# Adding the expert rows of the two prompt tiles onto the residual with accumulating DMA transfers

## The chip, the cores and the metric

The kernel runs on one core of one Trainium2 chip. The metric is device time in microseconds (us) for one execution. A core has five engines that matter here: PE (TensorE, matmuls), DVE (VectorE), ACT (ScalarE), POOL (GpSimd) and SP (SyncE, which here only issues transfers), and 16 DMA engines that all DMA queues of the core share.

## The reference

One decoder step over 256 prompt tokens and 8 sequences of 4 sample tokens, 288 tokens of 2048 float32 values. Only the last part matters for this change:

```
x = x + concat(conv_out, pool_out) @ w_out          # the residual after the mixer
h = rmsnorm(x, g_ffn)
gates = top-1 group of 4, then top-2 of its 8 experts, softmax weights times the group's probability
for e in 32 experts:  y += gates[:, e] * ((silu(h @ w_gate[e]) * (h @ w_up[e])) @ w_down[e])
x = x + y
return x * rsqrt(mean(x * x) + eps) * g_final       # for every token
```

Each token has exactly two experts, so `y` is the sum of two rows per token. An expert has 12 MB of weights (gate, up and down, 4 MB each), so the loop over 32 experts reads some 400 MB.

## The kernel before

Experts are handled in pairs, with up to 64 tokens (rows) for each. PE multiplies the rows of an expert by its gate and up weights (line 839), ACT and DVE form silu(gate) * up (lines 1127 and 1495), PE transposes that (line 908) and multiplies it by the down weights (line 915). ACT and DVE scale the two halves of the result by the gate weight into `ysb`, and POOL scatters its rows with an indirect DMA (line 1658) into a DRAM scratch tensor, `yexp_dram` (`expert_rows` in the profile). There a token has four half rows of 1024 values next to each other: the two halves of its first expert's row, then the two of its second's. A line of the tensor seen as `by_token` is a token, and its 4096 values are the first expert's row (c = 0) and the second's (c = 1).

The last expert, 31, isn't scattered. A block of zeros is scattered in its place, early in the loop (line 1685, counted by `zero_out`), and its result goes from PSUM into the SBUF tile `ylast` (ACT, lines 1135 and 1137). PE then brings it into token order with one-hot matrices (line 970, eight results of 128x512, four for each prompt tile, counted by `part_mm`).

The weights live in a ring of four slots of 32 KB per partition, filled by SP in program order. For expert 31 these are its gate chunks, its up chunks and then its down weights in two halves (line 535 calling `down_half`, the transfer stands at line 459), each half 2 MB with 16 KB for each partition. PE's line 915 works for expert 31 column by column: eight matmuls need the first half only, the other 24 begin with some that need the second half (lines 921 to 930).

Behind those weights SP issues, in this order: the four loads of expert rows for the two prompt tiles (line 558, t = tile, c = first or second expert, 1 MB each in runs of 8 KB), once PE has read half of expert 31's gate and up weights, whose slots they overwrite; the rows of the sample tokens (line 563, eight loads of 64 KB in runs of 2 KB); the broadcast of `g_final` (lines 564 and 566). Transfers of SP run on DMA queue q1, those of POOL on q0, those of ACT on q10.

The residual of the prompt tiles is put into natural column order by ACT (line 1117, `residual_in_order`, tile `x1n` in ring slot 0, counted by `x1n_ready`).

The tail then runs on DVE in a written order: for tile 0, first expert's rows plus residual (line 1535), plus second expert's rows (line 1539, signals `first_sum`); for tile 1, line 1535; the four additions of expert 31's part for tile 0 (line 1464, `add_part(0)`); line 1539 for tile 1; `mean_square(0)` (lines 1468 and 1469), which waits for ACT's sums of squares of tile 0 (line 1162); `add_part(1)`; the inverse root and the gain for tile 0 (line 1476); `mean_square(1)`; the inverse root for tile 1 and the sample rows; their gains (lines 1551 and 1476) and the output transfers.

All engines have a branch for overflow blocks (`n_over > 0`), on which nothing runs with these inputs.

Of the kernel before, what the change touches and what calls it, by code (L numbers as in the profile page):

```python
# [6 lines left out]
ALU = mybir.AluOpType  # L7
# [4 lines left out]
P = 128  # L12
D = 2048
# [5 lines left out]
T0 = (0, 128, 256)  # L19
# [12 lines left out]
NE, NG, EG = 32, 4, 8  # L32
# [8 lines left out]
OVP = (2 * NTOK // CAP + 1) // 2  # L41
PAIRS = NE // 2
# [46 lines left out]
class Chain:  # L89
# [10 lines left out]
    def link(self, ins):  # L100

        self.step(ins)
        self.engine.wait_ge(self.sem, self.base + self.n)
# [11 lines left out]
def hybrid_decoder_step(nc, x_prompt, x_sample, state_conv, state_pool, g_mix, w_in, w_dw, b_dw, ln_g, ln_b,  # L115
# [3 lines left out]
    with ctx:  # L119
        def sb(name, shape, dt=F32):  # L120
            return ctx.enter_context(nc.sbuf_tensor(name, shape, dt))

        def sem(name):
            return ctx.enter_context(nc.semaphore(name))


        yexp_dram = nc.dram_tensor("expert_rows", [NTOK * 4, D // 2], F32).ap()
# [31 lines left out]
        rs = sb("rs", [P, TT])  # L159
# [53 lines left out]
        def words(t, off, n, parts=P):  # L213
            return t[0:parts, off:off + n]

        def dyn(t, off, n, parts=P):
            return t[0:parts, bass.DynSlice(off, n)]
# [33 lines left out]
        yg = ring[:, 1:3, 0:2 * D].rearrange("p t (c d) -> p t c d", c=2)  # L251
        yq = words(arena, SLOT + 2 * D, 2 * QC).rearrange("p (c d) -> p c d", c=2)
        gfin = words(arena, SLOT + 2 * D + 2 * QC, D)
        gfq = words(arena, SLOT + 3 * D + 2 * QC, QC)
        same_token = earlier
        x1n = words(arena, 0, 2 * D).rearrange("p (t d) -> p t d", t=2)
# [38 lines left out]
        y_out = [sem(f"y_out{s}") for s in range(2)]  # L295
# [11 lines left out]
        waited = sem("waited")  # L307
        zero_ready = sem("zero_ready")
        zero_out = sem("zero_out")
        yg_in = [[sem(f"yg_in{t}{c}") for c in range(2)] for t in range(2)]  # L310
        yq_in = [sem(f"yq_in{c}") for c in range(2)]
        act_over = sem("act_over")
        rest_zero = sem("rest_zero")
        x1n_ready = sem("x1n_ready")
# [26 lines left out]
        gu_used = sem("gu_used")  # L341
# [61 lines left out]
        first_sum = sem("first_sum")  # L403
# [6 lines left out]
        win = w_in[0].rearrange("(k p) c -> p k c", p=P)  # L410
        wout = w_out[0].rearrange("(k p) c -> p k c", p=P)
        wpool = w_pool[0].rearrange("g (a p) d -> p (g a) d", p=P)
        wgate = w_gate[0].rearrange("e (p k) f -> p e k f", p=P)
        wup = w_up[0].rearrange("e (p k) f -> p e k f", p=P)
        wdown = w_down[0].rearrange("e (h p j) d -> p e h j d", h=2, j=2)
# [5 lines left out]
        def _(sp):  # L421
# [101 lines left out]
            for e in (NE - 2, NE - 1):  # L523
                m = e % 4
# [13 lines left out]
            with sp.If(n_over > 0):  # L538
                sp.wait_ge(x1n_ready, 2)
                with sp.Fori(0, OVP) as j:  # L540
# [7 lines left out]
                    for s in range(2):  # L548
                        sp.wait_ge(y_out[s], 16 * (PAIRS + j) + 16 - 16 * s)
                        sp.sem_inc(scattered, 1)  # L550
            by_token = yexp_dram.rearrange("(t c) d -> t (c d)", c=4)
            sp.wait_ge(zero_out, 16)
            for s in range(2):
                sp.wait_ge(y_out[s], 16 * (PAIRS - s))
            sp.wait_ge(gu_used, 4 * (NE - 1) + 2)
            for t in range(2):
                for c in range(2):
                    sp.dma_start(yg[:, t, c, :], by_token[T0[t]:T0[t] + P, c * D:(c + 1) * D]).then_inc(yg_in[t][c], 16)
            sp.wait_ge(gu_used, 4 * NE)
            for c in range(2):  # L560
                for q in range(4):
                    d0 = c * D + q * QC
# [425 lines left out]
        def _(act):  # L988
# [166 lines left out]
            def root(n, a, b):  # L1155
                act.wait_ge(act_in, 5 + n)
                act.activation(sq[:, a:b], va[:, a:b], ACT.Sqrt).then_inc(sqrt_done, 1)

            for t in range(2):
                for c, to in ((0, ss), (1, ssp)):  # L1160
                    act.wait_ge(part_added, 4 * t + 4 if c else 4 * t + 3)
                    act.activation(yg[:, t, 1, c * (D // 2):(c + 1) * (D // 2)], yg[:, t, 0, c * (D // 2):(c + 1) * (D // 2)],
                                   ACT.Square, accum_out=to[:, t:t + 1]).then_inc(act_chain, 1)
                if t == 0:
                    root(0, 0, 1)
# [10 lines left out]
        def _(dve):  # L1176
            ch = Chain(dve, dve_chain)
            link = ch.link
# [46 lines left out]
            with dve.Fori(0, 4) as g:  # L1225
# [6 lines left out]
                for w in range(W):  # L1232
                    for cc in range(2):
# [4 lines left out]
                        else:  # L1238
                            dve.wait_ge(conv_chain, PERC * g + 2 * w + cc - 1)
                            ins = dve.scalar_tensor_tensor(out=(fin if w == W - 1 else dst), in0=src, scalar=wdw[:, cc, w:w + 1],  # L1240
                                                           in1=dst, op0=ALU.mult, op1=ALU.add)
# [57 lines left out]
            for t in range(TT):  # L1299
                ch.step(dve.scalar_tensor_tensor(out=lg[0:TS[t], t, :], in0=ps[6][0:TS[t], t * NR:(t + 1) * NR], scalar=rs[0:TS[t], t:t + 1],  # L1300
                                                 in1=bias[0:TS[t], :], op0=ALU.mult, op1=ALU.add))
# [35 lines left out]
            for e in range(2):  # L1337
                for t in range(TT):
# [4 lines left out]
                                          in0=r4c[:, :, :, None].to_broadcast([P, TT, NG, EG]), scalar=-BIG,  # L1343
                                          in1=lg[:, :, NG:NR].rearrange("p t (g e) -> p t g e", g=NG), op0=ALU.mult, op1=ALU.add))
# [3 lines left out]
                                          scalar=-2 * BIG, in1=sel[:, :, :].rearrange("p t e -> p (t e)"), op0=ALU.mult, op1=ALU.add))  # L1348
# [7 lines left out]
            def one_hot(m):  # L1356

                dve.tensor_scalar(slot[:, :, :], slot[:, :, :], float(-P), None, ALU.add).then_inc(key_ready, 1)
                dve.wait_ge(key_ready, m)
                for c, dst in ((0, hot0), (1, hot)):  # L1360
                    dve.tensor_tensor(dst, slots, slot[:, c, :][:, :, None].to_broadcast([P, TT, P]), ALU.is_equal).then_inc(hot_chain, 1)  # L1361
                dve.wait_ge(hot_chain, 3 * m - 1)
                dve.tensor_tensor(hot, hot, hot0, ALU.add).then_inc(hot_chain, 1)
                dve.wait_ge(hot_chain, 3 * m)
                dve.tensor_tensor(hot, hot, rs[:, :, None].to_broadcast([P, TT, P]), ALU.mult).then_inc(hot_ready, 1)

            def inputs(m, b):

                dve.wait_ge(xgT_mm, 4 * m + b + 1)
                dve.tensor_tensor(xgT[:, 4 * b:4 * b + 4, :], ps[SELB[b]][:, :].rearrange("p (k s) -> p k s", k=4),  # L1370
                                  gfp[:, 4 * b:4 * b + 4, None].to_broadcast([P, 4, P]), ALU.mult).then_inc(xgT_ready, 1)
# [83 lines left out]
                link(dve.memset(ssb[:, :], 0.0))  # L1455

            def add_part(t):
                dve.wait_ge(first_sum, t + 1)
                for m in range(2):
                    for h in range(2):  # L1460
                        n = 4 * t + 2 * m + h
                        seg = yg[:, t, 0, 1024 * h + 512 * m:1024 * h + 512 * (m + 1)]
                        dve.wait_ge(part_mm, n + 1)
                        dve.tensor_tensor(seg, seg, ps[PARTB[t][2 * m + h]][:, :], ALU.add).then_inc(part_added, 1)  # L1464

# [7 lines left out]
                rsqrt(va[:, a:b], sq[:, a:b], rs[:, a:b], tn[:, a:b], 4 + n)  # L1473

            def gain(t, d0, d1):
                dve.scalar_tensor_tensor(out=yg[:, t, 0, d0:d1], in0=yg[:, t, 0, d0:d1], scalar=rs[:, t:t + 1], in1=gfin[:, d0:d1],  # L1476
                                         op0=ALU.mult, op1=ALU.mult).then_inc(out_ready, 1)

            def last_one_hot():
# [44 lines left out]
            with dve.If(n_over > 0):  # L1524
                with dve.Fori(0, OVP) as j:
                    for b in range(4):
                        inputs(PAIRS + j, b)
                    one_hot(PAIRS + j + 1)
                    pair(PAIRS + j, ahead=False)
                dve.wait_ge(x1n_ready, 4)  # L1530

            for t in range(2):
                dve.wait_ge(yg_in[t][0], 16)
                dve.wait_ge(x1n_ready, t + 1)
                link(dve.tensor_tensor(yg[:, t, 0, :], yg[:, t, 0, :], x1n[:, t, :], ALU.add))
                if t == 1:
                    add_part(0)
                dve.wait_ge(yg_in[t][1], 16)
                dve.tensor_tensor(yg[:, t, 0, :], yg[:, t, 0, :], yg[:, t, 1, :], ALU.add).then_inc(first_sum, 1)
            mean_square(0).then_inc(act_in, 1)  # L1540
            add_part(1)
            inverse_root(0, 0, 1)
            dve.wait_ge(gfin_in, 16 * 5)
# [14 lines left out]
        def _(pool):  # L1558
            ch = Chain(pool, pool_chain)
            link = ch.link  # L1560
# [100 lines left out]
            def scatter(i, last=False, over=False):  # L1661

                for s in range(2):
                    n = 2 * i + s
                    if last and s == 1:
                        pool.sem_inc(ysb_free[s], 1)
                        pool.sem_inc(dcur_ready, 1)
                        break
                    if not (isinstance(i, int) and i == 0):
                        pool.wait_ge(y_out[s], 16 * i - 16 * (s if over else 0))  # L1670
                    pool.sem_inc(ysb_free[s], 1)
                    if isinstance(i, int) and i == 0:
                        pool.wait_ge(dst_ready, 2)
                    pool.tensor_copy(cur_d[:, s:s + 1], dyn(dst_i, n, 1)).then_inc(dcur_ready, 1)  # L1674
                    pool.wait_ge(dcur_ready, n + 1)
                    pool.wait_ge(y0_ready, n + 1)
                    pool.wait_ge(y1_ready, n + 1)
                    pool.sem_inc(waited, 1)
                    scatter_rows(ysb[:, s, :], cur_d[:, s:s + 1], y_out[s])
# [11 lines left out]
            with pool.If(n_over > 0):  # L1691
                with pool.Fori(0, OVP) as j:
                    scatter(PAIRS + j, over=True)


# [23 lines left out]
```

## Time and profile before

| | |
|---|---|
| median of 3 runs | 1326.02 us (1325.19 to 1326.32) |
| the profiled execution | 1325.73 us, span 1323.9 us |
| mean granted TensorE clock | 0.985 |
| busy: PE, DVE, ACT, POOL | 1240.6, 350.8, 119.9, 134.1 us |
| DMA queue q1 (SP) | 71808 packets, 455.36 MB, 83.9% of 16 engines' span |
| DMA queue q0 (POOL) | 5392 packets, 7.87 MB, 2.0% |

The span runs from the first to the last instruction of the profiled execution. Its time is 1.8 us more than the span. A DMA share of 100% means that all 16 DMA engines were busy; packets of one engine can overlap in the records, so a share can be somewhat over 100%. The number of the packets' bytes and their share of a window give the time of one packet on its engine.

### The profile page before, as it was taken

The page shows a single profiled execution, that of the slowest core. Times are in us where ns is not written, and L with a number is a line of the kernel's source. Part 1 is how long each engine was busy: PE and PEld are TensorE (multiplying, and loading weights), DVE is VectorE, ACT ScalarE, POOL GpSimd, SP SyncE. Part 2 cuts the span into 40 slices and gives each one's busy share as a digit, 9 for nine tenths or more (in the row PEclk, how much of TensorE's full clock was granted, in tenths as well). Part 3 has the DMA queues.
Part 4 walks back from the last instruction along what each step waited for, and adds up shares of the span by engine and source line. Part 5 has one row for each costly group of instructions (what it writes and reads, how often), then busy time and mean ns, then how long its engine had stood idle before and what let it go on. Part 6 is the DMA issues. An engine that isn't in the chain of part 4 may idle for free.

```text
span 1323.9 us, 15403 instructions
## 1 busy us (share of the span) xinstructions
PE 1240.6 (94%) x6286; PEld 686.6 (52%) x6286; DVE 350.8 (26%) x715; ACT 119.9 (9%) x242; POOL 134.1 (10%) x183
## 2 busy tenths in 40 slices
PE   9999999999999999988999999999999989989974
PEld 7777777777755445434443444434444544434421
DVE  5699974001342111120101011020101111010206
ACT  3100014000310000000000000000000000000022
POOL 6111394000000100000000000000000000000000
PEclk9999999999999999999999999999999999999998
DMA  9344424664579999999999999999999999999997
GB/s 289 136 151 149 142 96 147 248 254 159 210 281 416 409 429 426 427 430 430 427 430 431 430 430 425 429 429 428 430 429 433 428 430 427 428 428 427 424 422 264
DMA packets 77807, 465.26 MB, mean 351 GB/s; under 512 B 7263, under 2 KB 49375, under 8 KB 52243
## 3 DMA queue, kind: packets, MB, share of 16 engines
q1 hardware_dynamic: 71808, 455.36, 83.9%
q0 software_dynamic: 5392, 7.87, 2.0%
q10 hardware_dynamic: 571, 1.53, 0.3%
q8 instruction: 26, 0.43, 0.1%
q14 instruction: 10, 0.08, 0.0%
HBM read 457.20 MB, written 20.80 MB: 361 GB/s over the span
## 4 chain that ended last, share of the span: by engine, by line
PE 55%; DMA 42%; DVE 1%; ACT 0%; issue 0%; DVEq 0%; POOL 0%; SPq 0%; POOLq 0%
DMA arena<-in_w_up_dram 30%; PE bank L839 21%; PE bank L648 21%; DMA arena<-in_w_gate_dram 10%; PE bank L831 4%; PE bank L915 4%; DMA arena<-expert_rows 1%; PE bank L612 1%; PE bank L727 1%; DMA arena<-in_w_out_dram 1%; PE bank L596 1%; PE bank L745 0%; DVE arena L1464 0%; DVE arena L1476 0%; PE bank L581 0%
## 5 line engine op out<-in xcount | busy, mean ns | idle before, releaser
L839 PE MATMUL bank<-arena,xT 128*64 128x512 f32 x2040 | 456.5, 606 | 44.7 <-DMA arena<-in_w_up_dram 35.8
L839 PEld LDWEIGHTS bank<-arena,xT 128*64 128x64 f32 x2040 | 149.7, 140 | 348.9 <-issue 287.8
L648 PE MATMUL bank<-arena 128*128 128x288 f32 x1152 | 283.9, 408 | 0.0
L648 PEld LDWEIGHTS bank<-arena 128*128 128x128 f32 x1152 | 219.1, 191 | 63.5 <-issue 3.2
L915 PE MATMUL bank<-arena,aT 128*64 128x512 f32 x1024 | 228.7, 599 | 17.8 <-ACT aT L1129 15.2
L831 PEld LDWEIGHTS bank<-x1w,x1r 128*128 128x128 f32 x1536 | 173.9, 192 | 26.3 <-issue 25.2
L831 PE MATMUL bank<-x1w,x1r 128*128 128x128 f32 x1536 | 180.0, 277 | 0.9 <-ACT x1r L1094 0.9
L915 PEld LDWEIGHTS bank<-arena,aT 128*64 128x64 f32 x1024 | 72.5, 137 | 153.5 <-issue 138.7
L1495 DVE TENSOR_TENSOR a_sb<-sl_sb,bank 128x256 f32<-128x256 f32 x32 | 19.5, 608 | 476.0 <-ACT sl_sb L1127 476.0
L1658 POOL DMA_INDIRECT expert_rows<-ysb,cur_d x31 | 30.2, 973 | 836.7 <-DVE ysb L1515 809.9
L1240 DVE SCALAR_TENSOR_TENSOR arena<-arena,wdw 128x256 f32<-128x256 f32 x240 | 104.4, 514 | 0.1
L1515 DVE TENSOR_SCALAR ysb<-bank,wslot 128x512 f32<-128x512 f32 x31 | 23.3, 751 | 257.6 <-PE bank L915 257.6
L1370 DVE TENSOR_TENSOR xT<-bank,gfp 128x512 f32<-128x512 f32 x64 | 42.7, 685 | 52.3 <-PE bank L831 52.3
L1127 ACT ACTIVATE sl_sb<-bank 128x256 f32<-128x256 f32 x32 | 12.3, 383 | 456.5 <-PE bank L839 456.5
L1140 ACT ACTIVATE ysb<-bank,wslot 128x512 f32<-128x512 f32 x31 | 21.3, 687 | 231.8 <-PE bank L915 222.2
L1286 DVE TENSOR_TENSOR xT<-bank,xT 128x288 f32<-128x288 f32 x16 | 7.3, 458 | 126.6 <-PE bank L648 108.4
L1641 POOL TENSOR_TENSOR arena<-arena 128x844 f32<-128x844 f32 (+3 forms) x10 | 34.5, 3453 | 6.1 <-ACT arena L1041 5.4
L1129 ACT COPY aT<-bank 128x256 f32<-128x256 f32 x32 | 11.9, 372 | 162.4 <-PE bank L908 162.4
L1674 POOL COPY cur_d<-dst_i 128x1 int32 (+1 forms) x31 | 6.3, 202 | 187.0 <-DVE dst_i L1443 187.0
L1627 POOL TENSOR_TENSOR ysb<-arena,wdw 128x992 f32<-128x992 f32 x8 | 17.1, 2152 | 0.3
L1361 DVE TENSOR_TENSOR x1w<-dealt,slot 128x384 f32<-128x384 f32 x32 | 16.4, 555 | 0.6
L1089 ACT ACTIVATE ysb<-xT 128x576 f32<-128x576 f32 (+1 forms) x9 | 5.7, 629 | 119.3 <-DVE xT L1286 119.3
(283 smaller groups left out, 446.5 us busy)
## 6 DMA issues: line engine op xcount, KB each, us to landing
arena<-in_w_down_dram SPq DMA_DIRECT2D x27, 4096.0 KB, 29.9
arena<-in_w_up_dram SPq DMA_DIRECT2D x41, 2048.0 KB, 20.7
arena<-in_w_gate_dram SPq DMA_DIRECT2D x19, 4096.0 KB, 26.7
arena<-in_w_gate_dram SPq DMA_DIRECT2D x16, 2048.0 KB, 20.5
arena<-in_w_up_dram SPq DMA_DIRECT2D x7, 4096.0 KB, 26.9
arena<-in_w_in_dram SPq DMA_DIRECT2D x11, 2048.0 KB, 8.1
arena<-in_w_gate_dram SPq DMA_DIRECT2D x19, 1024.0 KB, 9.7
arena<-in_w_out_dram SPq DMA_DIRECT2D x8, 2048.0 KB, 8.6
```

The lines of the kernel that those rows point to most:

```text
L648: last = pe.matmul(ps[bank][:, 0:NTOK], wsl[a][:, k, cc * P:(cc + 1) * P], rhs[:, k, :], start=(n == 0), stop=(n == KT - 1))
L831: last = pe.matmul(ps[SELB[b]][:, (k % 4) * P:(k % 4 + 1) * P], x1r[:, t, k * P:(k + 1) * P], hot[:, t, :], start=(t == 0), stop=(t == TT ...
L839: mm = pe.matmul(ps[4 + s][BLK * h:BLK * (h + 1), :], xgT[:, k, BLK * s:BLK * (s + 1)], w[:, :, 256 * h:256 * (h + 1)], start=(k == 0), st ...
L915: mm = pe.matmul(ps[2 + col][BLK * h:BLK * (h + 1), :], aT[:, j * P + BLK * half:j * P + BLK * (half + 1)], wdn[m][:, q * D + 1024 * h + 5 ...
L1140: act.activation(ysb[:, s, 0:512], ps[2][:, :], ACT.Copy, scale=dyn(wslot, n, 1)).then_inc(y0_ready, 1)
L1240: ins = dve.scalar_tensor_tensor(out=(fin if w == W - 1 else dst), in0=src, scalar=wdw[:, cc, w:w + 1], in1=dst, op0=ALU.mult, op1=ALU.add)
L1370: dve.tensor_tensor(xgT[:, 4 * b:4 * b + 4, :], ps[SELB[b]][:, :].rearrange("p (k s) -> p k s", k=4), gfp[:, 4 * b:4 * b + 4, None].to_bro ...
L1495: dve.tensor_tensor(a_sb[:, :].rearrange("p (j f) -> p f j", j=2), sl_sb[:, :].rearrange("p (f j) -> p f j", j=2), ps[4 + s][:, 256:512].r ...
L1515: dve.tensor_scalar(ysb[:, s, 512:1024], ps[3][:, :], dyn(wslot, n, 1), None, ALU.mult).then_inc(y1_ready, 1)
L1627: pool.tensor_tensor(prod[:, cc, :, :].rearrange("p (s t) w -> p s t w", s=NSEQ), windows, taps, ALU.mult).then_inc(prod_ready, 1)
L1641: link(pool.tensor_tensor(dst[:, :, lo_:ULINE], src[:, :, lo_:ULINE], src[:, :, lo_ - n:ULINE - n], ALU.add))
L1658: pool.indirect_dma_start(out=yexp_dram, out_offset=bass.IndirectOffsetOnAxis(ap=at, axis=0), in_=rows, in_offset=None, bounds_check=4 * N ...
```

## The change

SP's four loads of expert rows and DVE's four additions of 128x2048 are gone. In their place POOL issues four transfers that add 1 MB of `yexp_dram` each onto `x1n` in SBUF (`accum_op=ALU.add`): first c = 0 for both tiles, as soon as the scatters and `x1n` are ready, then c = 1 for each tile once that tile's first has landed. `add_part`, the squares and the gain take `x1n` as their input instead of `yg[:, t, 0, :]`. Because `x1n` is not one of the slots of expert 31's weights, there is no wait for PE (`gu_used`) in front of them. DVE's order is now `add_part(0)`, `mean_square(0)`, `add_part(1)`, and on as before.

```diff
-        yg_in = [[sem(f"yg_in{t}{c}") for c in range(2)] for t in range(2)]
+        summed = [[sem(f"summed{t}{c}") for c in range(2)] for t in range(2)]
...
 # SP
             sp.wait_ge(zero_out, 16)
             for s in range(2):
                 sp.wait_ge(y_out[s], 16 * (PAIRS - s))
-            sp.wait_ge(gu_used, 4 * (NE - 1) + 2)
-            for t in range(2):
-                for c in range(2):
-                    sp.dma_start(yg[:, t, c, :], by_token[T0[t]:T0[t] + P, c * D:(c + 1) * D]).then_inc(yg_in[t][c], 16)
             sp.wait_ge(gu_used, 4 * NE)
...
 # ACT
-                    act.activation(yg[:, t, 1, c * (D // 2):(c + 1) * (D // 2)], yg[:, t, 0, c * (D // 2):(c + 1) * (D // 2)],
+                    act.activation(yg[:, t, 1, c * (D // 2):(c + 1) * (D // 2)], x1n[:, t, c * (D // 2):(c + 1) * (D // 2)],
...
 # DVE
             def add_part(t):
-                dve.wait_ge(first_sum, t + 1)
+                dve.wait_ge(summed[t][1], 16)
...
-                        seg = yg[:, t, 0, 1024 * h + 512 * m:1024 * h + 512 * (m + 1)]
+                        seg = x1n[:, t, 1024 * h + 512 * m:1024 * h + 512 * (m + 1)]
...
-                dve.scalar_tensor_tensor(out=yg[:, t, 0, d0:d1], in0=yg[:, t, 0, d0:d1], scalar=rs[:, t:t + 1], in1=gfin[:, d0:d1],
+                dve.scalar_tensor_tensor(out=yg[:, t, 0, d0:d1], in0=x1n[:, t, d0:d1], scalar=rs[:, t:t + 1], in1=gfin[:, d0:d1],
...
-                dve.wait_ge(x1n_ready, 4)
-
-            for t in range(2):
-                dve.wait_ge(yg_in[t][0], 16)
-                dve.wait_ge(x1n_ready, t + 1)
-                link(dve.tensor_tensor(yg[:, t, 0, :], yg[:, t, 0, :], x1n[:, t, :], ALU.add))
-                if t == 1:
-                    add_part(0)
-                dve.wait_ge(yg_in[t][1], 16)
-                dve.tensor_tensor(yg[:, t, 0, :], yg[:, t, 0, :], yg[:, t, 1, :], ALU.add).then_inc(first_sum, 1)
+
+            add_part(0)
             mean_square(0).then_inc(act_in, 1)
...
 # POOL, behind its last scatter
+            pool.wait_ge(zero_out, 16)
+            for s in range(2):
+                pool.wait_ge(y_out[s], 16 * (PAIRS - s))
+            for c in range(2):
+                for t in range(2):
+                    if c == 0:
+                        pool.wait_ge(x1n_ready, t + 1)
+                    else:
+                        pool.wait_ge(summed[t][0], 16)
+                    pool.dma_start(x1n[:, t, :], by_token[T0[t]:T0[t] + P, c * D:(c + 1) * D], accum_op=ALU.add).then_inc(summed[t][c], 16)
```

The overflow branch of POOL gets waits for its own scatters and for `x1n`, in the place of DVE's.

## Rows read from the trace of the kernel before

**Rows 1.** The page, part 4: shares of the chain that ended last, by engine.

```profile
PE 55%; DMA 42%; DVE 1%; ACT 0%; issue 0%; DVEq 0%; POOL 0%; SPq 0%; POOLq 0%
```

**Rows 2.** The chain of waits at the end: start us, us, what the end waited for.

```profile
1283.28 0.33 SPq L558
...
1284.14 18.55 DMA arena<-expert_rows
...
1302.72 2.30 DVE arena L1535
...
1305.04 2.48 DVE arena L1464 x4
1307.52 2.20 DVE arena L1539
```

**Rows 3.** Timeline of PE, 1290 to 1316: start us, us, instructions, idle time and its releaser.

```profile
1292.05 1.94 PE L915 MATMUL bank<-arena,aT 128*64 128x512 f32 x8 [0.46 <-ACT aT L1129]
1294.61 5.37 PE L915 MATMUL bank<-arena,aT 128*64 128x512 f32 x24 [0.61 <-DMA arena<-in_w_down_dram]
1301.75 3.70 PE L970 MATMUL bank<-lns,wr 64*128 64x512 f32 x16 [1.77 <-issue]
```

**Rows 4.** Timeline of ACT, 1296 to 1324, the squares of tile 0.

```profile
1306.96 1.06 ACT L1162 ACTIVATE arena<-arena 128x1024 f32<-128x1024 f32 x1 [4.73 <-DVE arena L1464]
...
1308.96 0.19 ACT L1162 ACTIVATION_READ_ACCUMULATOR arena<-arena 128x1 f32 x1
```

**Rows 5.** Timeline of DVE, 1296 to 1324.

```profile
1309.91 2.48 DVE L1464 TENSOR_TENSOR arena<-arena,bank 128x512 f32<-128x512 f32 x4
...
1315.35 0.15 DVE L1468 TENSOR_TENSOR va<-ss,ssp 128x1 f32<-128x1 f32 x1
```

**Rows 6.** Timelines of ACT, POOL and SP ahead of the tail.

```profile
1273.17 7.37 ACT L1117 COPY arena<-x1r 128x2048 f32<-128x2048 f32 x2
...
1274.30 0.98 POOL L1658 DMA_INDIRECT expert_rows<-ysb,cur_d  x1 [25.26 <-POOLq L1667]
...
1290.08 3.58 SPq L563 DMA_DIRECT2D arena<-expert_rows  x8
```

**Rows 7.** DMA queues, 1226 to 1227: packets, MB, share of 16 engines.

```profile
q1 hardware_dynamic: 26, 0.43, 100.5%
q0 software_dynamic: 26, 0.00, 1.5%
```

**Rows 8.** DMA queues, 1277 to 1278 (q1 alone), then q0 of 1278 to 1279.

```profile
q1 hardware_dynamic: 62, 0.43, 102.5%
...
q0 software_dynamic: 19, 0.06, 15.2%
```

**Rows 9.** All DMA packets, 1287 to 1294, by size.

```profile
DMA packets 270, 2.90 MB, mean 414 GB/s; under 512 B 30, under 2 KB 30, under 8 KB 30
```

**Rows 10.** All DMA packets, 1295 to 1299; then queue q0 alone, 21 to 22.

```profile
DMA packets 229, 1.67 MB, mean 418 GB/s; under 512 B 25, under 2 KB 25, under 8 KB 25
...
q0 software_dynamic: 53, 0.21, 95.6%
```

**Rows 11.** DMA, 1302 to 1307: packets by size, then queue q1.

```profile
DMA packets 412, 1.28 MB, mean 257 GB/s; under 512 B 110, under 2 KB 110, under 8 KB 305
...
q1 hardware_dynamic: 410, 1.26, 103.6%
```

**Rows 12.** Stages: window, length, busy us of PE, PEld, DVE, ACT, POOL; granted clock, DMA share, GB/s.

```profile
1260.00:1264.00 4.00, 1.31 (x9) 0.76 (x9) 1.37 (x6) 0.76 (x2) 0.00 (x0) 1.00 0.97 406
1264.00:1268.00 4.00, 4.00 (x12) 1.36 (x10) 0.00 (x0) 0.00 (x0) 0.00 (x0) 0.57 1.00 418
```

**Rows 13.** Timeline of PE, the down weights of expert 30 right behind.

```profile
1263.77 8.79 PE L915 MATMUL bank<-arena,aT 128*64 128x512 f32 x32 [1.99 <-DMA arena<-in_w_down_dram]
```

More of the change, by code:

```diff
@@ L412, in hybrid_decoder_step @@
         wpool = w_pool[0].rearrange("g (a p) d -> p (g a) d", p=P)
+        by_token = yexp_dram.rearrange("(t c) d -> t (c d)", c=4)
         wgate = w_gate[0].rearrange("e (p k) f -> p e k f", p=P)
@@ L550, in _ @@
                         sp.sem_inc(scattered, 1)
-            by_token = yexp_dram.rearrange("(t c) d -> t (c d)", c=4)
             sp.wait_ge(zero_out, 16)
@@ L1693, in _ @@
                     scatter(PAIRS + j, over=True)
+                for s in range(2):
+                    pool.wait_ge(y_out[s], 16 * (PAIRS + OVP - s))
+                pool.wait_ge(x1n_ready, 4)
+            pool.wait_ge(zero_out, 16)
+            for s in range(2):
+                pool.wait_ge(y_out[s], 16 * (PAIRS - s))
[6 more added lines that the diff above has]
+                    pool.dma_start(x1n[:, t, :], by_token[T0[t]:T0[t] + P, c * D:(c + 1) * D], accum_op=ALU.add).then_inc(summed[t][c], 16)
 _INS = ["x_prompt", "x_sample", "state_conv", "state_pool", "g_mix", "w_in", "w_dw", "b_dw", "ln_g", "ln_b", "w_pool",
```

## The prediction

> **What bounds the kernel now.** I read the page's chain first. Over the whole span it alternates between PE and DMA [rows 1]: the expert loop needs 12 MB of weights per expert and the DMA engines are full nearly throughout. The change touches none of that loop before about 1283 us, so everything is decided in the last 41 us, and I read the chain of waits there. It leaves PE at 1283, goes through SP's issue of the expert row loads, then through 18.55 us of DMA until 1302.69, and then it stays on DVE: the residual sum of tile 1, the four additions of expert 31's part, the second sum of tile 1, and on [rows 2]. So the loads of expert rows and three of DVE's steps stand on the path. Their other neighbour is PE: the second half of expert 31's down weights releases line 915 at 1294.61, and the 24 matmuls behind it end at 1299.98; after ACT's last copy the one-hot products (line 970) start at 1301.75 [rows 3]. Each is two instructions, 3.70 / 8 = 0.46 us, so the first product would be there for DVE at about 1302.3 (call this X). DVE's additions of it began only at 1305.04 [rows 2]: 2.7 us of slack on PE's side, all that the tail can win at first.
>
> **Part 1: what the removed sums give.** Before, `add_part(1)` began at 1309.91 [rows 5] and everything behind it is unchanged: `mean_square(1)` comes 5.44 us later (1315.35) [rows 5], the end of the span 8.55 us after that. I therefore follow only T, the start of `add_part(1)`. The span becomes 1323.9 + (T - 1309.91), the profiled time 1325.73 + (T - 1309.91), and since that execution was 0.3 us under the median of the runs, the time to be measured is 1326.02 + (T - 1309.91), or T + 16.1.
>
> If the accumulated rows were there in time, DVE would start `add_part(0)` at X. ACT began its first square 1.92 us after DVE's start (1306.96 against 1305.04) and ended its second with the read of the accumulator at 1309.15, 4.1 us after it [rows 2, 4]; then come `mean_square(0)` and `add_part(1)`, with 0.3 us between. That gives T = X + 4.5 = 1306.8, 3.1 us earlier than before. DVE's 4 x 2.3 us of removed sums are not worth 9 us: the two of tile 0 lay beside PE's line 915, the last overlapped ACT's squares. What is late next is ACT's squares, since nothing of DVE's is left to fill that wait.
>
> **Part 2: when the new transfers start.** POOL has nothing behind its last scatter, issued at 1274.30 [rows 6]; SP's issue at 1283.28 also waited for PE [rows 2]. The scatter's first packets are seen just behind 1278: in 1277 to 1278 q1 has 62 packets and q0 no row, in the next microsecond q0 has 19 [rows 8]. So a POOL transfer needs about 3.8 us from its issue to its first packet. SP's issue waits for the scatter to land as well, so it has landed by 1283.2, and I take 1283.0; `x1n` is done at 1273.17 + 7.37 = 1280.54 [rows 6]. POOL issues (t 0, c 0) at about 1283.1 and (t 1, c 0) half a microsecond behind; first packets at 1287. The removed wait for PE gives only 0.2 us. The path from the issue of a c = 1 transfer to its first packet, 3.8 us, comes after its c = 0 has landed, but meanwhile the other tile's c = 0 fills the engines.
>
> **Part 3: what they take from the weights.** This decides. Before, the row loads stood on q1 behind expert 31's down weights; they could not delay them. Now they come on q0, and the two queues take turns packet by packet: in 1226 to 1227 q1 and q0 each had 26 packets [rows 7], although q1's are 16 KB and q0's tiny. One of q1's costs 16 x 1.005 / 26 = 0.62 us on its engine [rows 7]. How many weight packets are left at 1287? The window 1287 to 1294 holds 270 packets less 30 tiny ones, 2.90 MB; with x of 16.4 KB and y of 8.2 KB, x + y = 240 and 2x + y = 354, so x = 114, or 7.1 per engine [rows 9]. Each of these now lets one accumulating packet of cost a pass. The second half of the down weights lands 7.1a later than 1294.6 (the slowest engine may have nine left), and X with it: on PE's side T = 1306.8 + 7.1a. PE's side gains nothing if a is over 0.44 us.
>
> **Part 4: the price of an accumulating packet.** The trace has none, so I bound it. In 1295 to 1299 the data packets were 8 KB each, (229 - 25) of them, and all engines full: a plain one cost 16 x 4 / 204 = 0.315 us [rows 10]. That is the low end: bytes written are the same. A packet that adds must also read the 8 KB it adds to, so its engine reads 16 KB, as for a weight packet of 16 KB: 0.62 us. The high end comes from q0 alone at the start of the kernel, where 53 packets of 4 KB took 95.6% of one microsecond of 16 engines, 0.29 us each [rows 10]; 16 KB read at that pace are 1.15 us. I take 0.62, which is between and rests on the only row of 16 KB packets.
>
> The Trainium skill, "Collectives: The Full Stack", section on the bandwidth ceiling, says of a reduction by the DMA engines that it is half as fast as a copy, since "the add needs two source reads" and not because the addition costs cycles. Scaled from the 8 KB row that rule would give 2 x 0.315 = 0.63 us and the same sum; a rule that the add is free would give the low end. No run shown yet tells which.
>
> **Part 5: when all four have landed.** There are 4 x 8 data packets per engine, 32a. They share the engines with the 7.1 weight packets and with the sample rows (line 563, issued from 1290.08 [rows 6]), 16 data packets of 2 KB per engine. In 1302 to 1307 there were 410 packets for 1.26 MB; 305 - 110 = 195 are of the 2 KB class, and with 105 of 8 KB at about 0.4 us those took (83 - 42) / 195 = 0.2 us each [rows 11]: 3.2 us. Starting from the landing of the second weight half in the trace, 1294.6, which holds the weights' own work and the lag of the slowest engine, all four are in at 1294.6 + 32a + 3.2 = 1297.8 + 32a. For a = 0.62 that is 1317.6. A gap does not add to it: (0, 0) lands at about 1287 + 8 x 1.24 + 1 = 1297.9, (0, 1) can have packets at 1301.8, and (1, 0) keeps the engines busy until about 1301.3. The broadcast of `g_final` is behind, some 4 us of small packets, and is needed 3.2 us after T; I take it as hidden, at up to 1 us if not.
>
> **The sum.** T is the later of 1306.8 + 7.1a and 1297.8 + 32a; from a = 0.36 on the transfers decide. With a = 0.62: 1311.2 and 1317.6. T = 1317.6, 7.7 us later than 1309.91, time 1333.7 us. I forecast 1333.5 us, slower by 0.6%: 3.1 us are won at the additions, 4.4 are lost again by the late weights, and another 6.4 by tile 1's second transfer. For a from 0.45 to 0.85 the formula gives 1328 to 1341.
>
> **PE's clock.** PE now waits for the second half of the down weights some 5 us rather than 0.61. Earlier, after 4 us with PE busy for 1.31, the granted clock was 0.57 for the next 4 us (mostly the lower of its two levels, 1.2 rather than 2.4 GHz) [rows 12], and the 32 matmuls took 8.79 us [rows 13] rather than the 1.94 + 5.37 of expert 31 [rows 3]. That is 1.5 us, hidden under the forecast (PE's side has 6.4 us to spare), but on the path if the transfers are cheap.
>
> **The rivals.**
>
> *The add is free, a = 0.315.* For it: one packet is written per packet, and shares over 100% show that reads and writes of an engine overlap [rows 11]. Against it: engines at 419 GB/s in all have no spare time to read twice. T = 1306.8 + 2.2 = 1309.0, transfers 1307.9, time 1325.1; with the clock's 1.5 us, 1326.6. No change that can be measured.
>
> *The weights are not held back at all (the other side).* If q0's packets came mostly after the weights (the start of an accumulating transfer longer than a scatter's 3.8 us, by some 4 us or more), or the engines served q1's first, the 3.1 us of part 1 would stay whole: T = 1306.8, time 1322.9, faster by 0.23%. It decides where fewer than two of the 7.1 packets let one of q0's pass, and where the transfers, begun at 1291.4, still need no more than 15.4 us with their 32a + 3.2, so a under 0.38. Against it: 26 to 26 packets [rows 7].
>
> *Accumulating rows are slow, a of 0.9 to 1.15.* For it: q0's pace when it was alone [rows 10], and that the last loads of before, without weights beside them, ran at 257 GB/s [rows 11]. T = 1297.8 + 36.8 = 1334.6, time 1350.7; at 0.9 it is 1342.7. Against it: q0's 4 KB rows among weights took 15.2% of 16 us for 15 rows, 0.16 us each [rows 8], which is the pace of q1's.
>
> **How the numbers follow.** Forecast (a 0.45 to 0.85): 0.47. Free add: 0.25, of which 0.20 within 0.2% and 0.05 slower, with the clock. Weights not held back: 0.10, of which 0.08 faster. Slow rows: 0.18. A change of 0.2%, 2.65 us, is about what a measurement of this kernel can tell from none. That makes faster 0.08, same 0.22, slower 0.70. The range of 1324 to 1346 leaves out the fast rival and the slow rival's upper half.
>
> **What would show it.** In the profile of the changed kernel: q0 and q1 packets in equal numbers from 1287 on, and a share of q0 from which a follows directly (0.62 forecast). The wait of PE's line 915 for the down weights 4 to 5 us longer than 0.61. `add_part(0)` starting late, on a transfer and not on PE; `add_part(1)` at about 1317.6 and also released by a DMA. The chain of waits going through accumulating transfers from 1287 to the last 14 us. The prediction is wrong if DVE's additions are released by PE (free add, or weights not held back, told apart by line 915's wait), or if the last transfer lands after about 1325 (slow rows).

## The result and the profile after

The changed kernel takes 1332.88 us (median of 4 runs, 1332.57 to 1335.14), the kernel before 1325.78 us beside it; the ratio is 1.0063, 95% interval 1.0051 to 1.0075 (the quotient of the two medians is 1.0054). It is slower; 1333.5 us was forecast. Its profiled execution took 1332.57 us with a span of 1330.8 us.

The chain of waits of the changed kernel, near its end (start us, us, what the end waited for); it answers to [rows 2]:

```profile
1283.77 14.37 DMA arena<-expert_rows
...
1298.42 0.86 POOL arena L1695
...
1304.77 12.05 DMA arena<-expert_rows
...
1317.45 1.88 DVE arena L1460 x3
```

Line 1695 is the accumulating transfer. DVE's three long steps of [rows 2] are gone from the chain, and 33 us of transfers and their issues stand there. DVE's timeline (start us, us, instructions, idle time before and its releaser), beside [rows 5]:

```profile
1310.60 2.48 DVE L1460 TENSOR_TENSOR arena<-arena,bank 128x512 f32<-128x512 f32 x4 [19.30 <-DMA arena<-expert_rows]
1314.73 0.16 DVE L1464 TENSOR_TENSOR va<-ss,ssp 128x1 f32<-128x1 f32 x1 [1.66 <-ACT arena L1158]
...
1316.85 2.48 DVE L1460 TENSOR_TENSOR arena<-arena,bank 128x512 f32<-128x512 f32 x4 [1.76 <-DMA arena<-expert_rows]
```

T, the start of `add_part(1)`, is 1316.85, and a DMA releases it. Before it was 1309.91: T is 6.94 us later, and the span grew by 6.9 us. So all of the difference lies in front of T.

PE's timeline, beside [rows 3]:

```profile
1292.25 1.94 PE L911 MATMUL bank<-arena,aT 128*64 128x512 f32 x8 [0.46 <-ACT aT L1125]
1300.34 7.79 PE L911 MATMUL bank<-arena,aT 128*64 128x512 f32 x24 [6.15 <-DMA arena<-in_w_down_dram]
1308.26 1.99 PE L966 MATMUL bank<-lns,wr 64*128 64x512 f32 x8
```

The wait for the second half of the down weights is 6.15 us instead of 0.61. The 24 matmuls behind it take 7.79 us instead of 5.37: in the stages view PE's granted clock is 0.50, the lower level, from 1299 to 1304. PE is 6.5 us late at the one-hot products, and still not last: both of DVE's `add_part` are released by a DMA. The margin is small, though. In e3_none below DVE started 1.2 us after the one-hot products and reached T 4.4 us later; by these, PE alone would have allowed T = 1308.26 + 1.2 + 4.4 = 1313.9 here (an estimate), 3 us before the transfers did.

The queues in 1288 to 1289 and, second, q0 in 1299 to 1300 (packets, MB, share of 16 engines):

```profile
q0 software_dynamic: 15, 0.12, 58.9%
q1 hardware_dynamic: 13, 0.21, 50.8%
...
q0 software_dynamic: 24, 0.20, 94.2%
```

15 accumulating packets of 8 KB beside 13 weight packets, and one costs 16 x 0.589 / 15 = 0.628 us, in the second window 16 x 0.942 / 24 = 0.628 us again. The DMA engines moved 252 GB/s at a share of 1.03 from 1299 to 1304, where before they moved 416 from 1294.6 to 1300.

### The profile page after: what moved, and what is told of

Same layout as the page of the kernel before. It is cut to its first block, busy times and chain, and to the rows that moved or that the text cites. A ratio compares the mean times of both kernels' runs of the same rounds, so it can differ in the third digit from the quotient of the medians.

```text
span 1330.8 us, 15398 instructions
## 1 busy us (share of the span) xinstructions
PE 1242.9 (93%) x6286; PEld 686.3 (52%) x6286; DVE 341.9 (26%) x711; ACT 120.0 (9%) x242; POOL 138.0 (10%) x187
## 4 chain that ended last, share of the span: by engine, by line
PE 54%; DMA 43%; DVE 1%; issue 1%; ACT 1%; POOL 0%; DVEq 0%; SPq 0%; POOLq 0%
DMA arena<-in_w_up_dram 28%; PE bank L644 21%; PE bank L835 20%; DMA arena<-in_w_gate_dram 10%; PE bank L911 4%; PE bank L827 3%; DMA arena<-in_w_down_dram 2%; DMA arena<-expert_rows 2%; PE bank L608 1%; PE bank L723 1%; DMA expert_rows<-ysb,cur_d 1%; PE bank L592 1%; PE bank L715 0%; PE bank L741 0%; DVE arena L1472 0%
## 5 line engine op out<-in xcount | busy, mean ns | idle before, releaser
L911 PE MATMUL bank<-arena,aT 128*64 128x512 f32 x1024 | 231.1, 604 | 23.4 <-ACT aT L1125 15.3
L827 PEld LDWEIGHTS bank<-x1w,x1r 128*128 128x128 f32 x1536 | 173.9, 192 | 26.3 <-issue 25.2
```

What stands on the lines that cost most here:

```text
L827: last = pe.matmul(ps[SELB[b]][:, (k % 4) * P:(k % 4 + 1) * P], x1r[:, t, k * P:(k + 1) * P], hot[:, t, :], start=(t == 0), stop=(t == TT ...
L911: mm = pe.matmul(ps[2 + col][BLK * h:BLK * (h + 1), :], aT[:, j * P + BLK * half:j * P + BLK * (half + 1)], wdn[m][:, q * D + 1024 * h + 5 ...
```

## Experiments

For the delay of the weights I use one measure: from the issue of the second half of the last down weights (1261.0 before) to its landing. It was 33.6 us before and 39.1 us with the change. I call the excess over 33.6 the delay; in the five traces without an early q0 transfer (before, e2_late, e3_none, e6_pe_residual, e7_gain_first) the landing took 32.6 to 33.7 us, so a delay is known to about 1 us only. The lead is the time from that issue to the first q0 transfer's issue.

| run | lead | delay | T | median, us | ratio to before (95%) |
|---|---|---|---|---|---|
| changed | 22.6 | 5.5 | 1316.85 | 1332.88 | 1.0063 (1.0051 to 1.0075) |
| e1_plain | 22.4 | 3.7 | 1310.46 | 1330.68 | 1.0040 (1.0028 to 1.0053) |
| e2_late | 33.6 | none | 1320.59 | 1337.22 | 1.0092 (1.0075 to 1.0108) |
| e3_none | | 0.1 | 1307.60 | 1324.20 | 0.9991 (0.9981 to 1.0000) |
| e4_split | 22.7 | 3.7 | 1317.07 | 1334.40 | 1.0069 (1.0052 to 1.0086) |
| e5_apart | 22.6 | 7.1 | 1313.78 | 1331.25 | 1.0051 (1.0036 to 1.0067) |
| e8_plain_again | 18.4 | 5.6 | 1314.57 | 1330.28 (one) | |
| e9_plain_awake | 19.1 | 4.8 | 1315.77 | 1328.88 | 1.0031 (1.0018 to 1.0043) |
| e10_awake | 23.0 | 6.2 | 1317.88 | 1332.49 | 1.0056 (1.0039 to 1.0073) |
| e11_changed_again | 19.9 | 10.2 | 1320.50 | 1333.18 | 1.0059 (1.0042 to 1.0076) |

Lead, delay and T are of each run's profiled execution, the median is of all. The executions reach the weights' issue at different times (1258.5 to 1261.9), so T of two of them is best compared as the distance from the first q0 issue.

**e1_plain: the price of the addition.**

```diff
-pool.dma_start(x1n[:, t, :], by_token[...], accum_op=ALU.add).then_inc(summed[t][c], 16)
+pool.dma_start(x1n[:, t, :], by_token[...]).then_inc(summed[t][c], 16)
```

> The changed kernel, but its four POOL transfers are plain copies onto the residual tile (so the sums of expert rows and residual are left out). Theory (an accumulating packet costs 0.63 us because its engine also reads what it adds to): a plain 8 KB packet of the same queue costs 0.31 to 0.33 us, the second half of the down weights is some 2.8 us later than before the change instead of 5.7, the transfers are in by about 1308, T (start of the last tile's additions of expert 31's part) is 1309.5 to 1312 and the time 1326 to 1328 us. Rival (queue q0 is slow whatever it carries): packets stay at about 0.6 us and the time at 1333 us.

Queue q0 of e1_plain, 1286 to 1287, and PE's and DVE's timelines:

```profile
q0 software_dynamic: 17, 0.14, 33.1%
...
1296.60 5.37 PE L911 MATMUL bank<-arena,aT 128*64 128x512 f32 x24 [1.67 <-DMA arena<-in_w_down_dram]
...
1305.93 2.48 DVE L1460 TENSOR_TENSOR arena<-arena,bank 128x512 f32<-128x512 f32 x4 [13.90 <-PE bank L966]
```

A plain packet costs 16 x 0.331 / 17 = 0.31 us, half of 0.628: the addition doubles it, and the queue is not slow by itself. The profiled execution took 1326.19 us, as expected, but the median of ten is 1330.68: the expected time is missed, and the first trace doesn't show why. Nor does the price of the addition explain most of the loss: the plain copies cost 5.2 us against the kernel before beside them (1325.47), the accumulating ones 7.1. And `add_part(0)` waits for PE here, no longer for a transfer; T is a tie, since the last transfer landed at 1310.44.

**e8_plain_again: the same kernel, a second trace.**

> e1_plain once more, for a second trace: its median (1330.7 us) lay 4.5 us over its profiled execution (1326.2 us). Theory (in most executions PE's clock falls during the longer wait for the down weights, which the first trace did not have): the 24 matmuls behind the wait take 7 to 8 us instead of 5.37, and the time is 1328 to 1332 us. Rival (the transfers' own chain varies): those matmuls take 5.4 us and the last plain transfer lands 15 us or more after its issue instead of 10.8.

PE's, POOL's and DVE's timelines of e8_plain_again:

```profile
1300.04 8.37 PE L911 MATMUL bank<-arena,aT 128*64 128x512 f32 x24 [5.57 <-DMA arena<-in_w_down_dram]
...
1279.22 1.16 POOL L1695 DMA_DIRECT2D arena<-expert_rows  x2 [7.38 <-DMA expert_rows<-ysb,cur_d]
...
1310.16 2.48 DVE L1460 TENSOR_TENSOR arena<-arena,bank 128x512 f32<-128x512 f32 x4 [18.58 <-PE bank L966]
```

The theory's lower clock is there (8.37 us), but it is not the whole: the transfers were issued 18.4 us behind the weights' issue instead of 22.4, and the delay is 5.6 us instead of 3.7. In these two traces that is the missing variable; the other executions left no trace. PE was ahead of its weights (its wait for the up weights of the last expert was 5.25 us, 3.55 in e1_plain), so the scatter went out earlier, so POOL's transfers did, with more weight packets still in q1. With a first q0 packet 4 us after its issue and 0.62 us for each weight packet left, (33.6 - 4 - 18.4) / 0.62 = 18 packets let one pass, 18 x 0.31 = 5.6 us: the measured delay. For e1_plain it is 11.6 packets and 3.6 us against 3.7. The rival is out: the last plain transfer landed about 11 us after its issue, as in e1_plain, and PE releases `add_part(0)`. So here the end is set by PE, whose weights come late and whose clock falls while it waits. That these two make up the 5 us of the medians is argued from two traces.

**e11_changed_again: the changed kernel measured again**, beside e9_plain_awake and e10_awake. No edit.

> The changed kernel itself, beside e9_plain_awake and e10_awake on the same chip. Theory: 1.0055 to 1.007 of the kernel before, T some 33 us after the first accumulating issue, PE's wait for the down weights about 6 us. Rival (the first result depended on the chip): outside 1.005 to 1.0075.

PE's, DVE's and POOL's timelines of e11_changed_again:

```profile
1305.78 7.99 PE L911 MATMUL bank<-arena,aT 128*64 128x512 f32 x24 [7.79 <-DMA arena<-in_w_down_dram]
...
1316.09 2.48 DVE L1460 TENSOR_TENSOR arena<-arena,bank 128x512 f32<-128x512 f32 x4 [22.39 <-PE bank L966]
...
1320.50 2.48 DVE L1460 TENSOR_TENSOR arena<-arena,bank 128x512 f32<-128x512 f32 x4
...
1281.78 1.90 POOL L1695 DMA_DIRECT2D arena<-expert_rows  x2 [7.24 <-DMA expert_rows<-ysb,cur_d]
```

The ratio repeats; the rest of what was expected does not: T is 38.7 us after the first issue, not 33, and PE's wait 7.79 us, not 6. This execution (1336.19 us, the longest of its four) had a lead of 19.9 us: 15.6 packets by the same count, x 0.628 = 9.8 us, measured 10.2. Here `add_part(0)` is released by PE, and T = 1320.50 follows PE, not the transfers. So the changed kernel has two bounds close to each other, and in these two executions it goes with the lead, that is with how far PE was ahead of its weights, which of them decides.

**e4_split: 4 KB rows.**

```diff
-                    pool.dma_start(x1n[:, t, :], by_token[T0[t]:T0[t] + P, c * D:(c + 1) * D], ...
+                    for h in range(2):
+                        d0 = c * D + h * (D // 2)
+                        pool.dma_start(x1n[:, t, h * (D // 2):(h + 1) * (D // 2)], by_token[T0[t]:T0[t] + P, d0:d0 + D // 2], ...
```

> The changed kernel with each accumulating transfer cut into two of 4 KB rows. Theory (queues alternate packet by packet, and an accumulating packet's price goes with its bytes): packets cost about 0.31 us, the second half of the down weights is 2.8 us late instead of 5.7, the sum of the accumulating packets stays 20 us, so T stays at 1316 to 1318 and the time at 1332 to 1334 us. Rival (queues share the engines' time, not turns): PE's wait stays at 6 us. Rival (fixed price per packet): the sum doubles and the time goes to 1350 us.

Queues q1 and q0 of e4_split, 1286 to 1287, and DVE's timeline:

```profile
q1 hardware_dynamic: 17, 0.26, 62.6%
q0 software_dynamic: 19, 0.08, 38.8%
...
1317.07 2.48 DVE L1460 TENSOR_TENSOR arena<-arena,bank 128x512 f32<-128x512 f32 x4 [0.56 <-DMA arena<-expert_rows]
```

One for one again, 16 x 0.388 / 19 = 0.327 us each. The delay is 3.7 us where e5_apart, with the same lead and 8 KB rows, has 7.1 and the changed kernel 5.5; T reads 1317.07, but that is 35.7 us after the first issue, where the changed kernel needs 33.1, and the median of 1334.40 lies a little over the 1332 to 1334 expected; the ratios, 1.0069 and 1.0063, can't be told apart. So PE's weights came earlier, and the end did not. The queues take turns by packets, and the price goes with bytes: a fixed price per packet would have added 20 us. On the turns the trace agrees with the Trainium skill, "DMA: Bandwidth & Descriptors", section "Queues, rings and completion order", where an engine goes round robin over the queue rows "at *packet* granularity"; a packet there is typically 9 to 17 descriptors, and what alternates here is the profile's packets, one row of 4 to 16 KB each. The expected 2.8 us was too low, since I counted nine packets; 3.7 / 0.327 are eleven. The count of e8_plain_again gives 3.6 us here, 6.7 for e10_awake (6.2 measured), 5.3 for e9_plain_awake (4.8) and 7.1 for both e5_apart and the changed kernel. The first of these two has 7.1, the changed kernel only 5.5, at the same lead; that I leave open.

**e2_late: the same transfers behind the weights.**

```diff
+            pool.wait_ge(half31_in[1], 16)
             for c in range(2):
```

> The changed kernel, but POOL issues its accumulating transfers only when the second half of expert 31's down weights has landed (1294.6). Theory (the sum of accumulating packets, 20 us of all engines, sets the end, and the weights they delay do not): PE's wait for the down weights is back at about 0.6 us, the first accumulating packet comes at about 1298.6, T = 1298.6 + 20 + 2 to 3 = 1321 and the time is 1337 us, slower than the change. Rival (the delay of PE is what costs): the time falls to 1330 us or less.

PE's and DVE's timelines of e2_late, then its queues: q1 alone from 1293 to 1294, q0 from 1294 to 1295:

```profile
1291.79 7.09 PE L911 MATMUL bank<-arena,aT 128*64 128x512 f32 x32 [0.46 <-ACT aT L1125]
...
1320.59 2.48 DVE L1460 TENSOR_TENSOR arena<-arena,bank 128x512 f32<-128x512 f32 x4 [0.39 <-DMA arena<-expert_rows]
...
q1 hardware_dynamic: 104, 0.15, 45.4%
...
q0 software_dynamic: 16, 0.13, 118.0%
```

PE doesn't wait for the weights at all, and the kernel is slower still: T is 27.96 us after the first issue. Held behind the weights the transfers cost 12 us, ahead of them 7, so with the price of an addition in them a later place is worse; that the early place costs too is what e1_plain and e8_plain_again show. The expected T of 1321 was met partly by luck: in this execution the weights landed at 1291.9, not 1294.6, and the first q0 packet came 1.7 us after the issue (1292.63), not 4, while T came 26.3 us behind that packet and not 22 to 23.

**e3_none: what the removed sums can give.** The four transfers are left out, DVE waits for `x1n_ready`.

> The changed kernel without its four accumulating transfers (expert rows of the prompt tiles are left out of the sum; DVE waits for the residual copy instead). Theory (what the removed DVE sums can give is bounded by PE's one-hot products and ACT's squares): T = 1306.8, PE sets it, the time is 1322.9 us, 3 us faster than before. Rival (the 9 us of removed DVE sums come off the path): 1317 us or less; rival (another wait is next): 1325 us or more.

PE's and DVE's timelines of e3_none:

```profile
1301.98 3.70 PE L966 MATMUL bank<-lns,wr 64*128 64x512 f32 x16 [2.03 <-issue]
...
1303.19 2.48 DVE L1460 TENSOR_TENSOR arena<-arena,bank 128x512 f32<-128x512 f32 x4 [12.23 <-PE bank L966]
...
1307.60 0.69 DVE L1460 TENSOR_TENSOR arena<-arena,bank 128x512 f32<-128x512 f32 x1
```

PE releases DVE, as the theory has it. T is 13.0 us behind the landing of the weights (1294.6), against 15.3 before: 2.3 us, not 3.1. The median is 1.3 us under before's, and its interval reaches up to no gain. More than that this order of DVE's work does not bring here, even with transfers that cost nothing.

**e5_apart: do the waits between the transfers cost?** The second experts' rows go onto a zeroed tile of their own, `x1m`, so that all four are issued together.

```diff
+            link(pool.memset(x1m, 0.0))
...
-                    pool.dma_start(x1n[:, t, :], ...
+                    pool.dma_start((x1n, x1m)[c][:, t, :], ...
```

> The changed kernel, but the second experts' rows are added onto a zeroed tile of their own, so that all four accumulating transfers are issued together and none waits for another (that tile is left out of the sum). Theory (the engines are full throughout, the serial waits between transfers cost nothing): T stays at 1315 to 1317.5 and the time at 1331.5 to 1334 us. Rival (the chain landing, issue, 4 us to the first packet is on the path): T falls by about 4 us and the time to 1329 us.

DVE's timeline of e5_apart:

```profile
1313.78 2.48 DVE L1462 TENSOR_TENSOR arena<-arena,bank 128x512 f32<-128x512 f32 x4 [0.79 <-DMA arena<-expert_rows]
```

T is 32.7 us after the first issue (1281.12), 33.1 in the changed kernel, while the ratio is 1.0051 against 1.0063, with intervals that overlap. The 4 us of the rival are not in the trace, where 0.4 us are; the medians, 6.0 and 7.1 us over before's, differ by 1.1 us, which their intervals can't tell from nothing.

**e10_awake and e9_plain_awake: PE's clock.** 24 matmuls on constants (12 in e9_plain_awake) in front of PE's wait for the second half of the weights, so that PE has work while it waits.

```diff
+                                if col == 0 and q == 2:
+                                    stay_awake(24)
                                 if col == 0 and q % 2 == 0:
                                     pe.wait_ge(half31_in[q // 2], 16)
```

> The changed kernel, with twenty-four such matmuls in front of the same wait. Theory (the accumulating transfers set the end, PE's lower clock is covered by them): the 24 matmuls behind the wait take 5.4 us instead of 7.8, yet T and the time stay within 1 us of the changed kernel, 1.0055 to 1.007 of the kernel before. Rival (PE's lower clock is part of the loss): 2 us faster, 1.0045 or less.

PE's and DVE's timelines of e10_awake:

```profile
1301.90 5.37 PE L911 MATMUL bank<-arena,aT 128*64 128x512 f32 x24
...
1317.88 2.48 DVE L1462 TENSOR_TENSOR arena<-arena,bank 128x512 f32<-128x512 f32 x4 [2.45 <-DMA arena<-expert_rows]
```

The 24 matmuls are back at 5.37 us and nothing is won: 1.0056 against 1.0059 for the changed kernel beside it. In an execution like this one, with a lead of 23.0 us, the lower clock is covered by the transfers; in e11_changed_again it is not.

> e1_plain, with twelve 128x128 matmuls on constants (their result is unused) put in front of PE's wait for the second half of the last down weights, so that PE works through most of its wait. Theory (PE's clock is what makes e1_plain slow): the median falls from 1330.7 to 1326.5 to 1328 us. Rival (the transfers' chain varies, PE is not the bound): it stays at 1329 to 1332 us.

1328.88 us, 1.0031 (1.0018 to 1.0043) against 1.0040 for e1_plain: the intervals overlap, and the median lies between the two expectations, so this is inconclusive. In its trace the 24 matmuls took 5.37 us, but the one-hot products behind a further 3.58 us of PE's idling took 6.33 instead of 3.70, so the clock's loss had only moved.

**e6_pe_residual and e7_gain_first: another way to free DVE.** From the kernel before: PE adds tile 1's residual in PSUM (`ident` times `x1n`), DVE drops one sum; e7 also issues `g_final` before the sample rows.

```diff
+                        if t == 1:
+                            mm = pe.matmul(ps[PARTB[t][2 * m + h]][:, :], ident[:, :],
+                                           x1n[:, 1, 1024 * h + 512 * m:1024 * h + 512 * (m + 1)], start=False, stop=True)
```

> The kernel before, but tile 1's residual is added by PE into the PSUM banks of expert 31's part (four matmuls with the identity) instead of by DVE, and DVE's remaining sum of tile 1 stands behind the additions of tile 0. Theory (before, DVE's order of sums is the tail's bound, with 3.1 us to win): add_part(0) starts at 1302.3 instead of 1305.04, the last row load lands at 1306.5, T = 1308.8, time 1324.7 us, 0.08% faster. Rival (the four more matmuls delay the sample rows' chain and ACT's last square): no gain, 1325.8 us.

> As e6_pe_residual, and the broadcast of g_final is issued ahead of the sample tokens' rows. Theory: the 2 KB packets of the sample rows slow the last row loads; with 8 KB packets behind them instead these land up to 1 us earlier, T 1307.8 to 1308.8, time 1323.8 to 1324.7 us. Rival (the last loads' pace does not depend on what is behind them, or the later sample rows hold PE): the same as e6_pe_residual or slower, 1324.7 to 1326 us.

PE's and DVE's timelines of e6_pe_residual:

```profile
1305.12 1.12 PE L972 MATMUL bank<-lns,wr 64*128 64x512 f32 x2
1306.17 1.12 PE L975 MATMUL bank<-arena,ident 128*128 128x512 f32 x2
...
1317.02 0.16 DVE L1554 TENSOR_SCALAR va<-bank 128x1 f32<-128x1 f32 x1 [1.48 <-PE bank L990]
```

Both are slower than before: 1.0045 (1.0020 to 1.0070) and 1.0035 (1.0018 to 1.0053), in the medians 2.3 and 3.4 us; the two can't be told apart, so the order of `g_final` shows nothing. `add_part(0)` did start early, but a product and an addition now take 1.05 us each, where the eight products of [rows 3], sixteen instructions, took 3.70 us together: there each instruction takes 0.59 us too, but they run two at a time, one on each half of PE's rows, and an addition between two products ends that. The sample rows' products behind them are late, and DVE waits 1.48 us for their sum. That is the rival's mechanism, and worse than its price: three of e6's eleven executions took 1339 us, which no trace here explains and which pull its ratio above that of the medians (1.0017). No version tried that computes the whole result beats the kernel before.

## Why the prediction was right, and where its steps were not

- **The price of an accumulating packet**, 0.62 us: measured 0.628, on which nearly all of the sum hangs. e1_plain shows that it is the addition (0.31 without), and e4_split that it goes with the bytes. That the engine reads 16 KB for 8 KB written fits both, but no run separates this reason from another that doubles the price of each byte. The number agrees with the Trainium skill, "Collectives: The Full Stack", section on the bandwidth ceiling: half the rate of a copy, for two source reads. The free add and the slow rows (0.9 us and more) both fall.
- **The transfers set T**, 1317.6 forecast, 1316.85 in the profile: right there, and e2_late and e10_awake bear it out. Not right for every execution: in e11_changed_again PE sets it. From the landing of the weights before (1294.6) to T the packets take 32 x 0.628 = 20.1 us and 2.2 us are left for the sample rows and all else, where the sum had 3.2.
- **What the weights lose** was mis-sized. 7.1 packets (4.4 us) were forecast; 5.5 us were measured in the profiled execution and 10.2 in e11_changed_again. I took the mean number of packets of an engine and gave the slowest engine's nine only in brackets; the count that fits most runs (e4_split) is eleven at this lead. And I took the lead from one execution, though it varies (19.9 to 23.0 us in the three traces of accumulating transfers issued like these).
- **What the removed sums give**: 3.1 us forecast, 2.3 measured (e3_none). The failed term is X: I had the first one-hot product after 0.46 us, but in e3_none PE started at 1301.98 and DVE only at 1303.19, behind four instructions, since two products run at the same time.
- **The start**: issue at 1283.77 instead of 1283.1, 4.2 us to the first packet instead of 3.8. Small.
- **PE's side of the sum**, 1306.8 + 7.1a: too early throughout. It left PE 6.4 us to spare, some 3 us were left in the profile and none in e11_changed_again. It shows best in the rival of a free addition: for packets of 0.315 us it gave 1325.1 us, 1326.6 with the clock, a change that can't be measured. e1_plain has such packets and its median is 1330.68, clearly slower than before. Only the price of the addition, which put the transfers last, kept this error out of the forecast.
- **PE's clock**: named, at 1.5 us and covered; the loss was 2.4 us, and covered in the profile and in e10_awake. In e11_changed_again it stands on the path.

The 1333.5 us are close because an overstated gain and an understated delay of PE both lay beside the transfers, not because every step held.

## What to carry to other kernels

An accumulating transfer saves an instruction of an engine and costs DMA time: here 0.63 us instead of 0.31 us for each 8 KB packet. Where the DMA engines are full, as at the end of a weight stream, moving sums onto them put 20 us of their time on the path, where plain loads had taken 10 (32 x 0.315), to free 2.3 us of DVE's. A transfer moved from the queue behind the weights to another queue takes its turns among them, so count the packets still ahead, with the earliest start that any execution has; the earlier it starts, the more it takes from the weights. With plain copies at the same place the kernel was still 5 us slower than before, so a cheaper transfer there would not have saved the change.

## What the runs showed of the hardware that was not expected

- A lead shorter by 4.0 us made the last weights land 1.9 us later with plain packets (e1_plain and e8_plain_again), one shorter by 2.7 us 4.7 us later with accumulating ones (changed kernel and e11_changed_again): in both pairs the execution whose PE ran ahead ended later.
- A POOL transfer took 3.7 us (plain) and 4.2 us (accumulating, and the indirect scatter) from its issue to its first packet where the DMA engines were full, but 1.7 us (accumulating, e2_late) where the engines' share was 0.43 to 0.45 in between.
- A 64-row product that alternates with 128-row products of the identity took 1.05 us for its two instructions (e6_pe_residual), against 0.46 us on average where the 64-row products stand together and run two at a time.
